# Input x stored so that a partition's row of four token blocks is contiguous

**Profiler page.** The page is one execution under the profiler, slowest core; times in us unless marked ns, Lnnn a source line. Parts: engine busy times, 40 slices in busy tenths (PEclk is TensorE's granted clock), DMA queues, the critical chain, the costliest instruction groups (busy, mean ns, idle before and its releaser), DMA issues.

```text
span 684.7 us, 14060 instructions; the slowest of 8 cores (680.5 to 684.7 us)
## 1 busy us (share of the span) xinstructions
PE 596.0 (87%) x4461; PEld 358.5 (52%) x4528; DVE 444.2 (65%) x777; ACT 475.6 (69%) x839; POOL 247.8 (36%) x302
## 2 busy tenths in 40 slices
PE   0029999969989999999998699999999999998895
PEld 0026566647656565554544455665647556455442
DVE  0304667659789898886776842756647566576776
ACT  2608998969999988667463734768567675677685
POOL 6000317635577545516520002042331413403374
PEclk9999999989999999998999899999999999999998
DMA  8999507640545040436789484221517216225544
GB/s 234 198 163 226 98 1 124 103 106 3 116 78 131 13 106 8 111 65 154 192 260 241 163 135 80 72 47 54 98 42 157 47 55 105 60 98 169 185 168 183
DMA packets 41796, 79.56 MB, mean 116 GB/s; under 512 B 3534, under 2 KB 28778, under 8 KB 38908
## 3 DMA queue, kind: packets, MB, share of 16 engines
q0 software_dynamic: 7408, 40.16, 32.3%
q1 hardware_dynamic: 34316, 38.50, 17.8%
HBM read 90.47 MB, written 22.04 MB: 164 GB/s over the span
## 4 chain that ended last, share of the span: by engine, by line
PE 66%; DMA 12%; DVE 8%; ACT 6%; issue 6%; POOL 1%; SPq 1%; DVEq 0%; ACTq 0%; another core or an unknown queue 0%; POOLq 0%
PE P L620 19%; DMA mem<-ada_w 6%; PE P L797 6%; PE S L620 5%; PE O L620 4%; PE P L751 3%; DMA y<-mem 2%; PE Y L620 2%; DMA mem<-x 2%; PE Y L751 2%; PE O L636 2%; PE Y L857 2%; PE X L620 1%; PE S L869 1%; PE O L891 1%
## 5 line engine op out<-in xcount | busy, mean ns | idle before, releaser
L620 PE MATMUL P<-hT,mem 128*128 128x512 bf16 x671 | 157.1, 379 | 5.6 <-ACT mem L1207 2.2
L620 PEld LDWEIGHTS P<-hT,mem 128*128 128x128 bf16 x688 | 65.5, 98 | 76.3 <-issue 7.0
L1901 POOL TENSOR_TENSOR mem<-mem 128x512 bf16<-128x512 f32 x24 | 27.8, 1158 | 138.4 <-ACT mem L1246 132.0
L1804 POOL TENSOR_TENSOR xe<-mem,zero 128x8 f32<-128x8 f32 x36 | 12.3, 348 | 109.0 <-DVE mem L1466 108.8
L1466 DVE TENSOR_TENSOR_SCAN mem<-consts_sb,mem 128x516 f32<-128x516 f32 x36 | 46.0, 1277 | 3.7
L1627 DVE TENSOR_TENSOR mem<-P,mem 128x512 bf16<-128x512 f32 x32 | 21.9, 683 | 39.1 <-PE P L620 33.3
L797 PE MATMUL P<-mem,hT 128*128 128x256 bf16 x384 | 45.3, 273 | 0.2 <-DVE mem L1630 0.2
L1871 POOL TENSOR_TENSOR ogT<-ogT,mem 128x512 bf16<-128x512 bf16 x24 | 30.3, 1267 | 28.8 <-ACT mem L1157 28.7
L1649 DVE TENSOR_TENSOR mem<-S,mem 128x512 bf16<-128x512 f32 x48 | 32.8, 684 | 11.7 <-PE S L869 11.5
L797 PEld LDWEIGHTS P<-mem,hT 128*128 128x128 bf16 x384 | 37.5, 98 | 5.3 <-issue 0.7
L1003 ACT ACTIVATE mem<-mem 128x1024 bf16<-128x1024 f32 x17 | 17.9, 1054 | 30.2 <-DVE mem L1559 28.6
(11 more groups left out here) (393 smaller groups left out, 1524.9 us busy)
## 6 DMA issues: line engine op xcount, KB each, us to landing
mem<-ada_w POOLq DMA_DIRECT2D x12, 1024.0 KB, 13.1
y<-mem SPq DMA_DIRECT2D x14, 512.0 KB, 6.6
mem<-x POOLq DMA_DIRECT2D x3, 2048.0 KB, 19.3
mem<-w_h POOLq DMA_DIRECT2D x6, 1024.0 KB, 10.6
mem<-x SPq DMA_DIRECT2D x12, 512.0 KB, 6.2
mem<-w_h POOLq DMA_DIRECT2D x8, 768.0 KB, 8.7
mem<-w_v POOLq DMA_DIRECT2D x8, 512.0 KB, 8.9
mem<-w_o POOLq DMA_DIRECT2D x4, 1024.0 KB, 12.2
```

The costliest lines, as they stand in the source:

```text
L620: mm = eng.matmul(bank[:, :], lhsT=W[:, kc, c0:c0 + 128], rhs=hT[:, kc, tok0:tok0 + 512], start=kc == 0, stop=kc == 7)
L1901: eng.tensor_tensor(out=rs1, in0=r1[n % 2], in1=gates(h)[:, p * 512:(p + 1) * 512], op=ALU.mult).then_inc(*g_w.up((h, p)))
```

**Starting point.**

| what | before |
|---|---|
| median of 3 runs | 688.89 us (686.56 to 689.18) |
| the profiled execution: its own time, span of its slowest core | 686.26 us, 684.7 us |
| PE, ACT, DVE, POOL busy | 87%, 69%, 65%, 36% |
| q0, the software queue | 7408 packets, 40.16 MB |
| q1, the hardware queue | 34316 packets, 38.50 MB |
| chain that ended last | PE 66%, DMA 12%, DVE 8%, ACT 6% |

**Task.**

```python
sh, sc, g = split(silu(cond) @ ada_w[l] + ada_b[l], 3)
h = rms_norm(x, norm_w[l]) * (1 + sc) + sh     # layer 0: x is the input
x = x + g * mixer(h)                           # two layers, then a final rms_norm
```

**Patch.** The host stores x as [3, 128, 4·1024]: group, partition, and then the four blocks' rows of that partition one behind the other. The load of a group is then 128 rows of 16 KB, where it was 512 rows of 4 KB. The later reads of single blocks take a 4 KB part of each such row.

```diff
-    x_d = din("x", [T, D])
+    x_d = din("x", [3, 128, 4 * D])
...
-        xq = [at(o, 4 * D).rearrange("p (b n) -> p b n", n=D) for o in (103488, 86112, 49152)]
+        xq = [at(o, 4 * D) for o in (103488, 86112, 49152)]
...
             def load_x(q):
-                eng.dma_start(out=xq[q], in_=x_d[512 * q:512 * (q + 1), :].rearrange("(b p) n -> p b n", p=128)).then_inc(*ld_x[q].up("x"))
+                eng.dma_start(out=xq[q], in_=x_d[q]).then_inc(*ld_x[q].up("x"))
...
             def x_in(b):
...
-                eng.dma_start(out=xin[i % 4], in_=x_d[b * 128:(b + 1) * 128, :]).then_inc(*ld_xi[i % 4].up(b))
+                eng.dma_start(out=xin[i % 4], in_=x_d[b // 4, :, (b % 4) * D:(b % 4 + 1) * D]).then_inc(*ld_xi[i % 4].up(b))
...
-        m.update(x=xs, ...
+        m.update(x=np.ascontiguousarray(xs.reshape(3, 4, 128, D).transpose(0, 2, 1, 3)).reshape(3, 128, 4 * D), ...
```

More of the change, by code:

```diff
@@ L2222 @@
         m = dict(shared)
-        m.update(x=xs, cond=cond, flag=flag, s0h=np.ascontiguousarray(s0h), s0g=np.ascontiguousarray(s0g),
+        m.update(x=np.ascontiguousarray(xs.reshape(3, 4, 128, D).transpose(0, 2, 1, 3)).reshape(3, 128, 4 * D), cond=cond, flag=flag, s0h=np.ascontiguousarray(s0h), s0g=np.ascontiguousarray(s0g),
                  s0r=np.ascontiguousarray(s0r), cosT=cs, sinT=sn)
```

**Outcome.** New time over old: 1.0061, so slower.

| what | before | with the change |
|---|---|---|
| median of 6 runs | 687.91 us | 692.56 us |
| ratio, 95% interval | | 1.0061, 1.0042 to 1.0081 |
| the profiled execution: own time, span of its slowest core | 686.26, 684.7 us | 691.01, 689.5 us |
| packets and MB of q0 | 7408, 40.16 MB | 6256, 40.16 MB |
| first projection matmul (L620), median of the 8 cores | 54.0 us | 57.2 us |

The kernel is slower by 0.6%, about 4.2 us. The same bytes move in 1152 fewer packets: three loads of 512 rows became three of 128. The first 57 us hold most of the loss; the rest arises before L797. Just ahead of L797 two other projections of layer 1 run, 16 matmuls at L620 (a record or two can be missing from a trace).

The account below looks back on a forecast made before the run. The DMA queues were taken to bound the kernel where the change acts, TensorE waiting for the fourth ada_w load until 48.12 us. Norms behind a late pos add 6 us: 688.9 + 6 = 695 us, range 688 to 702.

Parts of the forecast that it names:

- One tiny row per large row: DMA queues at the start: if they alternate by piece, the 16 rows between flag and pos need 14.7 us (+11).
- When pos lands: Start of the kernel: rows ahead of flag stretch by an estimated 12 us (5 to 20), and pos lands near 41.
- The norms come last: Sums of squares and norms end 14.3 us after pos, near 55; VectorE forms the modulation behind them, 6 us past 49.2.
- The microsecond saved on the load of x: Leading x loads: 16 pieces per DMA engine instead of 64 may save a microsecond of the 48.
- The 6 us stay: After the modulation TensorE is nearly full, so the 6 us delay stays in the total.
- The strongest way to not slower: Queues share by bytes or small rows pass early; pos before 35 us, slack hides it: 688 us; 0.07 faster, 0.24 within 0.5%.

**Why the prediction was right about the cause and too high on its price.**

**The main cause.** The DMA engines take turns between the queue of the large loads and the queue of the small ones, one row for one row (94 packets to 95 from 24 to 28 us). Two loads of x in rows of 16 KB instead of 4 KB therefore hold back every tiny row that is queued beside them, and when x is through at 20.0 us the rest of the tiny rows meets the 16 KB rows of `ada_w`, which came too late to meet them before. So `pos`, a load of 2 KB, lands at 37.6 us and not at 17.9. The sums of squares and the norms wait for it in program order and end at 51.0 us instead of 32.2, and the first projection of layer 0 comes at 57.2 us instead of 54.0 (median of the cores). That is 3.2 of the about 4.2 us lost. With the same layout in pieces of 4 KB the kernel took 1.0002 of the time before; with pieces of 16 KB and only the tables that wait for `pos` moved behind the norms 1.0018; with the change as it is 1.0061.

**One tiny row per large row: right.** The prediction asked whether the queues alternate by piece, and said that then the 16 small rows per engine between `flag` and `pos` would take 0.92 us each and 14.7 us in all; they took 0.82 us and 13.1. From 24 to 28 us the large loads moved 94 packets and the small ones 95. The large rows beside them were those of `ada_w` and no longer those of x.

**When pos lands: right in kind, 3 us over.** It put `flag` 12 us later and `pos` near 41 us; they came 10 us later and at 37.6. The 12 us was an estimate for rows issued earlier, with no row of their own to size it.

**The norms come last: right, with the sum's mis-sized terms.** It had the norms end near 55 us, 14.3 us behind `pos`, and the modulation formed 6 us later than the 49.2 of before. The norms ended at 51.0 us on the slowest core, and in the median of the cores the modulation was ready 2.8 us later and the first projection came 3.2 us later. Of the 4 us by which the norms were put too late, 3.4 are the late `pos`. Another 0.9 are the distance from `pos` to the end of the norms, 13.4 us and not 14.3: before, `pos` landed at 17.9 us and was first used at 18.85, as the decays were not ready, and with the change it was used at once. The size of the delay at the first projection hangs on which core is asked, too: the 49.2 us come from the slowest core before, where `ada_w` was used at 48.1 us, against 47.3 in the median.

**The microsecond saved on the load of x: not borne out.** The prediction said that larger pieces may save a microsecond of the 48. The last product of `ada_w` comes at 46.9 us where it came at 47.3 (median of the cores), and at 46.5 with the same layout in pieces of 4 KB. So no gain can be put down to the larger pieces. With the tables moved the first projection comes at 53.4 us, and with pieces of 4 KB at 53.5.

**The 6 us stay: right that the delay stays, and a part was missed.** The start's 3.2 us are never made up: from the first projection to the last transpose of layer 0's output it took 337.4 us before and 337.5 with the change. Behind that transpose another 2 us or so (342.5 to 344.5 us up to the first value projection of layer 1) are in the profiled execution of the change, part of which the ratio does not bear out (4.2 us in all). The prediction has no term for it. In the traces it comes from the granted clock of TensorE, which falls to its low level at the end of layer 0 on every core, and on four of eight cores with the change, and none before, was still low in the first projections of layer 1: on core 4 the same 15 matmuls took 5.46 us and not 3.40. Whether the layout makes this more frequent is open: it hit 17 of 40 cores in five kernels with rows of 16 KB and 2 of 24 in three with smaller ones, but with the rows padded, and with the late reads taken from the old layout, it hit two cores each, and two as well where pieces of 4 KB made the time the same as before. The 16 KB step of the late reads was suspected and is not a cause that padding would remove: 1.0068 with padding, 1.0061 without.

**The total came nearer by luck.** The prediction had 6 us, 695 in all. The part that it explained cost 3.2 us, about half; that the kernel lost 4.2 us is owed, as far as the traces show, to a term that it did not have.

**The strongest way to not slower** was that `pos` lands before 35 us and the slack hides it. The kernel with pieces of 8 KB is that case: `pos` at 27.9 us, norms ready 5.6 us ahead of the last product of `ada_w`, first projection at 53.2 us, 1.0013 (0.9992 to 1.0035).

**What to carry to other kernels.**

A larger piece in a bulk load is paid for by the small loads of other queues that run beside it: read from the trace how long tiny loads take, in pieces of their neighbour, before making those larger. Look also at which bulk load comes next in the queue; small rows that are held back can meet larger ones there. Then look at who waits for the tiny loads in program order; here a table used only in layer 1 stood ahead of the norms of layer 0, and moving it took away most of the loss. A load that already keeps its queue full gains little from fewer packets: the two loads of x that lead took 768 packets less, and no gain from it can be told from the difference between cores. Compare medians of the cores for this, and not the slowest core of one trace with the slowest of another.

**What the runs showed of the hardware that was not expected.**

- A load of 2 KB in 128 rows took 30.3 us from issue to landing beside 16 KB rows and 10.4 to 10.7 us beside 4 KB rows, on the same 16 DMA engines.
- Two queues with work shared the engines by packets, one for one, and not by bytes: 316 to 316 packets in 4 us beside 4 KB rows, 89 to 89 beside 16 KB rows, while the large loads moved 1.24 and 1.26 MB.
- The delay of the small rows does not stop at the loads of x: with pieces of 8 KB the 16 rows took 10.7 us, of which the last eight took 5.8 us after x had landed, 0.73 us each beside `ada_w`.
- The time from the last transpose to the first value projection of layer 1 has two values, 5.0 to 5.3 and 6.6 to 7.4 us. The long one occurred on just those 19 of 64 core traces in which the granted clock was still low in the matmuls between. The change's four such cores lie beside 0 to 5 in the other profiled executions, so a single profile cannot price a change of a microsecond there.
